# A feed-forward's first product by quarters with seven products, and its second product summed in PSUM

**Profile.** One profiled execution on the slowest core, in us unless ns is written; L12 is line 12 of the kernel. 1 busy time (PEld: TensorE's weight loads), 2 busy tenths in 40 slices (PEclk: granted clock), 3 DMA queues, 4 the chain that ended last, 5 costly groups with the idle time before them and its releaser, 6 DMA issues.

```text
span 3026.4 us, 33253 instructions
## 1 busy us (share of the span) xinstructions
PE 2947.1 (97%) x13509; PEld 2194.0 (72%) x13509; DVE 1355.7 (45%) x2010; ACT 636.8 (21%) x1063; POOL 1406.0 (46%) x818
## 2 busy tenths in 40 slices
PE   9999999899999999999999899999999999999997
PEld 5444457478888888888888556777777888887886
DVE  0599967746433236243416663212415432334223
ACT  1501046522100011111211462101113211111111
POOL 2000000056656657666677104445446666666665
PEclk9999999999999999999999999999999999999999
DMA  5011146143333333433433002332432333333332
GB/s 113 24 42 35 41 127 169 57 148 91 98 105 98 97 98 92 132 97 86 124 95 94 14 1 77 84 123 78 106 118 84 97 92 100 95 96 114 104 101 66
DMA packets 364919, 273.22 MB, mean 90 GB/s; under 512 B 14048, under 2 KB 334816, under 8 KB 364768
## 3 DMA queue, kind: packets, MB, share of 16 engines
q1 hardware_dynamic: 357568, 253.30, 29.1%
q10 hardware_dynamic: 4720, 10.68, 1.0%
q0 software_dynamic: 2480, 7.13, 0.9%
HBM read 262.59 MB, written 8.49 MB: 90 GB/s over the span
## 4 chain that ended last, share of the span: by engine, by line
PE 95%; DVE 2%; issue 2%; ACT 1%; DMA 0%; POOL 0%; ACTq 0%; DVEq 0%; POOLq 0%
PE PS L818 42%; PE PS L830 25%; PE PS L782 5%; PE PS L768 4%; PE PS L1056 4%; PE PS L449 3%; PE PS L916 2%; PE PS L467 2%; PE PS L487 2%; PE PS L1013 1%; PE PS L889 1%; PE PS L479 1%; PE PS L930 1%; DVE arena L557 1%; PE PS L745 1%
## 5 line engine op out<-in xcount | busy, mean ns | idle before, releaser
L1975 POOL TENSOR_SCALAR w_parts<-ring 128x1024 fp32r<-128x1024 f32 x382 | 425.8, 1115 | 1214.1 <-PE PS L830 382.3
L1978 POOL TENSOR_TENSOR w_parts<-ring,w_parts 128x1024 fp32r<-128x1024 f32 x382 | 943.4, 2470 | 31.9
L830 PE MATMUL PS<-w_parts,hid_high 128*128 128x512 f32 x1728 | 533.7, 390 | 6.3 <-issue 6.3
L818 PE MATMUL PS<-x1T_high,w_parts 128*128 128x512 f32 x1408 | 437.3, 389 | 0.0
L818 PE MATMUL PS<-hT_high,w_parts 128*128 128x512 f32 x1312 | 432.9, 405 | 2.2 <-POOL w_parts L1978 2.2
L830 PEld LDWEIGHTS PS<-w_parts,hid_high 128*128 128x128 f32 x1728 | 324.6, 188 | 76.3 <-issue 9.0
L830 PE MATMUL PS<-w_parts,hid_low 128*128 128x512 f32 x864 | 336.9, 390 | 0.0
L818 PE MATMUL PS<-h2T_high,w_parts 128*128 128x512 f32 x1024 | 321.1, 390 | 3.5 <-DVE h2T_low L1657 3.5
L818 PEld LDWEIGHTS PS<-x1T_high,w_parts 128*128 128x128 f32 x1408 | 264.3, 188 | 54.7
L818 PEld LDWEIGHTS PS<-hT_high,w_parts 128*128 128x128 f32 x1312 | 247.1, 188 | 64.3 <-issue 11.2
L818 PE MATMUL PS<-x1T_low,w_parts 128*128 128x512 f32 x704 | 273.9, 389 | 0.0
(11 more groups left out here) (266 smaller groups left out, 3744.5 us busy)
## 6 DMA issues: line engine op xcount, KB each, us to landing
ring<-in_w_ff SPq DMA_DIRECT2D x128, 512.0 KB, 3.8
ring<-in_w_in SPq DMA_DIRECT2D x112, 512.0 KB, 3.8
ring<-in_w_gu SPq DMA_DIRECT2D x88, 512.0 KB, 3.9
ring<-in_w_ada SPq DMA_DIRECT2D x48, 512.0 KB, 5.2
ring<-in_w_down SPq DMA_DIRECT2D x44, 512.0 KB, 3.6
ring<-in_w_out SPq DMA_DIRECT2D x32, 512.0 KB, 4.5
ring<-in_w_branch SPq DMA_DIRECT2D x16, 512.0 KB, 3.9
arena<-in_x SPq DMA_DIRECT2D x8, 512.0 KB, 6.2
```

Of the source, the lines that this page charges most:

```text
L818: mm = pe.matmul(PS[:, 2 * p + bank, :], w[:, q, k * P:(k + 1) * P], x[:, k, half_of(h)], start=(k == 0 and n == 0), stop=(k == KT - 1 and ...
L830: mm = pe.matmul(PS[:, 2 * p + half, :], x[:, k, at], w[:, q, half_of(half)], start=(first and n == 0), stop=(last and n == 2))
L1975: pool.tensor_scalar(w_high[:, q, :], ring[:, s, :], 1.0, 1.0, ALU.mult, ALU.mult).then_inc(weights_high, 1)
L1978: pool.tensor_tensor(w_low[:, q, :], ring[:, s, :], w_high[:, q, :].bitcast(F32), ALU.subtract).then_inc(weights_used[s], 1)
```

**Old kernel.**

| What | Value |
|---|---|
| time, median of three runs | 3028.52 us |
| span of the profiled execution | 3026.4 us |
| TensorE matmuls busy, of the span | 2947.1 us (97%), 13509 matmuls |
| GpSimd / VectorE / ScalarE busy | 1406.0 / 1355.7 / 636.8 us |
| granted TensorE clock, mean | 0.994 |
| first feed-forward, from its first to its last matmul, with the transposes after it | 718.7 to 1448.1 us |
| second feed-forward | 2304.4 to 3015.0 us |
| HBM read and written | 262.59 MB, 8.49 MB; 90 GB/s over the span |

**Computes.**

```python
D_MODEL, SEQ, FFN_HIDDEN, D_FF = 1024, 1024, 2816, 4096

# first block
gu = jnp.einsum('bsd,df->bsf', x, w_gu)
gate, up = gu[..., :FFN_HIDDEN], gu[..., FFN_HIDDEN:]
ffn = jnp.einsum('bsf,fd->bsd', jax.nn.silu(gate) * up, w_down)
return layer_norm(DEEPNORM_ALPHA * x + ffn, ln2_g, ln2_b)
...
# second block
h2 = rmsnorm(x, g_ff_pre) * (1.0 + scale_f[:, None]) + shift_f[:, None]
y2 = jnp.square(jax.nn.relu(h2 @ w_ff1)) @ w_ff2
return x + gate_f[:, None] * rmsnorm(y2, g_ff_post)
```

**Change tried.** In both feed-forwards a part of the hidden tiles is made as before ("plain": 4 of 22, 8 of 32). For the others the input is cut into two feature halves and two token halves, and a pair of weight column tiles (gate and up of one hidden tile, or two hidden tiles) into quarters of 512 x 128. Seven products of sums and differences of quarters (12 matmuls each) stand for the eight of before (8 matmul groups of 12). GpSimd makes four sums of weight quarters and seven low parts per group, ScalarE seven high parts; VectorE makes the sums of the input once, and adds up the products from PSUM in seven adds per group. All hidden tiles are stored to DRAM. When all are made, a second stage reads them back tile by tile, splits them, and adds all products of a token half in the eight PSUM banks. The input rows (x1, x3) are also stored to DRAM and read back, because their room is needed.

The diff, cut to its core:

```diff
+PLAIN1, PLAIN2 = 2, 4
+SEVENS1, SEVENS2 = FT - 2 * PLAIN1, (FFT - 2 * PLAIN2) // 2
...
+def ffn_order(plain, seven, out, down, turns, n_plain, n_seven, n_down, end):
+    order = [(plain, j) for j in range(n_plain)]
+    order += [(turns, i) for i in range(4, NB)]
+    order += [(plain, n_plain + j) for j in range(n_plain)]
+    order += [(seven, g) for g in range(n_seven)]
+    for h in range(2):
+        order += [(out, h)] + [(down, h * n_down + k) for k in range(n_down)]
+    return order + end
...
+        class Sevens:
+            def __init__(self, stage, g0, t0, n, x_high, x_low, t_high, t_low, temps, sums):
+                self.stage, self.n, self.sums = stage, n, sums
+                self.first, self.shared, self.c00, self.c01, self.c10, self.c11 = temps
+                b00, b10, b11 = ((slice(4 * r, 4 * r + 4), slice(512 * h, 512 * h + 512)) for r, h in ((0, 0), (1, 0), (1, 1)))
+                plain = [(x_high[:, k, at], x_low[:, k, at]) for k, at in (b00, b10, b11)]
+                t1, t2, t3, t4 = zip(t_high, t_low)
+                self.tokens = [plain[0], t2, t1, t3, plain[1], plain[2], t4]
+                self.g0, self.t0 = g0, t0
+                self.products, self.summed, self.split_high, self.split_low = products, weights_summed, half_high, half_low
+                self.first_kept, self.combined, self.taken = first_kept, combined, combined_taken
+            def quarters(self, g):
+                return [ring[:, L.slot(self.stage, g, c), 512 * h:512 * h + 512] for c in range(2) for h in range(2)]
+            def raw(self, n):
+                g, m = divmod(n, 7)
+                a00, a01, _, a11 = self.quarters(g)
+                s1, s2, s3, s4 = self.sums
+                return (a00, s2, s1, s3, a01, s4, a11)[m]
+            def part(self, n):
+                q, e = divmod(L.half(self.stage, n), 2)
+                return w_high[:, q, 512 * e:512 * e + 512], w_low[:, q, 512 * e:512 * e + 512]
+            def bank(self, n):
+                return (n + 6) % 8
+            def product(self, g, m):
+                return PS[:, self.bank(7 * g + m), :]
+            def bank_free(self, eng, n):
+                g, m = divmod(n, 7)
+                if m == 0:
+                    eng.wait_ge(self.first_kept, self.g0 + g + 1)
+                else:
+                    self.sums_here(eng, g, (0, 1, 4, 3, 5, 6, 7)[m])
+            def pair_free(self, eng, p):
+                for n in range(7 * self.n - 8, 7 * self.n):
+                    if self.bank(n) // 2 == p:
+                        self.bank_free(eng, n)
+            def pe(self, pe, t_before):
+                for n in range(7 * self.n):
+                    g, m = divmod(n, 7)
+                    pe.wait_ge(self.split_low, 7 * self.g0 + n + 1)
+                    if n >= 8:
+                        self.bank_free(pe, n - 8)
+                    elif n % 2 == 0:
+                        p = self.bank(n) // 2
+                        pe.wait_ge(psum_free[p], L.pairs_at[self.stage, 0][p])
+                    if g == 0 and m in (1, 2, 3, 6):
+                        pe.wait_ge(t_made, t_before + min(m, 4))
+                    high, low = self.part(n)
+                    x_high, x_low = self.tokens[m]
+                    for k in range(4):
+                        at = slice(k * P, (k + 1) * P)
+                        for i, (w, x) in enumerate(((high, x_high), (high, x_low), (low, x_high))):
+                            mm = pe.matmul(self.product(g, m), w[:, at], x[:, k, :],
+                                           start=(k == 0 and i == 0), stop=(k == 3 and i == 2))
+                    mm.then_inc(self.products, 1)
+            def keep_first(self, act, g):
+                self.after(act, g, 1)
+                if g:
+                    self.sums_here(act, g - 1, 5)
+                act.copy(self.first, self.product(g, 0)).then_inc(self.first_kept, 1)
+            def high(self, act, n):
+                if n >= 7 * self.n:
+                    return
+                g, m = divmod(n, 7)
+                part_here(act, L.halves[self.stage, n][1])
+                if m in (0, 4, 6):
+                    weights_here(act, self.stage, g, m // 5)
+                else:
+                    act.wait_ge(self.summed, 4 * (self.g0 + g) + {1: 2, 2: 1, 3: 3, 5: 4}[m])
+                act.copy(self.part(n)[0], self.raw(n)).then_inc(self.split_high, 1)
+            def pool(self, pool, g):
+                sums, splits = 4 * (self.g0 + g), 7 * self.g0
+                for c in range(2):
+                    weights_here(pool, self.stage, g, c)
+                if g:
+                    pool.wait_ge(self.split_low, splits + 7 * g)
+                a00, a01, a10, a11 = self.quarters(g)
+                s1, s2, s3, s4 = self.sums
+                pool.tensor_tensor(s1, a10, a11, ALU.add).then_inc(self.summed, 1)
+                pool.wait_ge(self.summed, sums + 1)
+                pool.tensor_tensor(s2, s1, a00, ALU.subtract).then_inc(self.summed, 1)
+                pool.tensor_tensor(s3, a00, a10, ALU.subtract).then_inc(self.summed, 1)
+                pool.wait_ge(self.summed, sums + 2)
+                pool.tensor_tensor(s4, a01, s2, ALU.subtract).then_inc(self.summed, 1)
+                for n in range(7 * g, 7 * g + 7):
+                    high, low = self.part(n)
+                    pool.wait_ge(self.split_high, splits + n + 1)
+                    pool.tensor_tensor(low, self.raw(n), high.bitcast(F32), ALU.subtract).then_inc(self.split_low, 1)
+            def after(self, eng, g, m):
+                eng.wait_ge(self.products, 7 * (self.g0 + g) + m)
+            def sums_here(self, eng, g, m):
+                eng.wait_ge(self.combined, 7 * (self.g0 + g) + m)
+            def taken_here(self, eng, n):
+                eng.wait_ge(self.taken, self.t0 + n)
+            def dve(self, dve, g, per_group):
+                def add(out, a, m):
+                    self.after(dve, g, m + 1)
+                    dve.tensor_tensor(out, a, self.product(g, m), ALU.add).then_inc(self.combined, 1)
+                dve.wait_ge(self.first_kept, self.g0 + g + 1)
+                add(self.shared, self.first, 1)
+                self.sums_here(dve, g, 1)
+                if g:
+                    self.taken_here(dve, per_group * g)
+                add(self.c01, self.shared, 2)
+                add(self.c10, self.shared, 3)
+                self.sums_here(dve, g, 3)
+                add(self.c11, self.c10, 2)
+                add(self.c00, self.first, 4)
+                add(self.c01, self.c01, 5)
+                self.sums_here(dve, g, 4)
+                add(self.c10, self.c10, 6)
+        class Down:
+            def __init__(self, stage, n0, sums, n_k, sevens, hidden, back, high, low):
+                self.stage, self.sums, self.n_k, self.sevens, self.hidden = stage, sums, n_k, sevens, hidden
+                self.back, self.high, self.low = back, high, low
+                self.n0, self.split_high, self.split_low = n0, hid_high, hid_low
+            def sp(self, sp, n, stored, value):
+                h, k = divmod(n, self.n_k)
+                self.sevens.after(sp, self.sevens.n - 1, 4)
+                if n >= 4:
+                    sp.wait_ge(self.split_low, self.n0 + n - 3)
+                sp.wait_ge(stored, value)
+                sp.dma_start(self.back[:, n % 4, :], self.hidden[k, :, half_of(h)]).then_inc(tile_moved[n % 4], 16)
+            def act(self, act, n):
+                act.wait_ge(tile_moved[n % 4], 16 * ((self.n0 + n) // 4 + 2))
+                if n >= 4:
+                    act.wait_ge(parts_used[L.part(self.stage, n - 4, 0)], L.part_uses(self.stage, n - 4, 0) + 1)
+                act.copy(self.high[:, n % 4, :], self.back[:, n % 4, :]).then_inc(self.split_high, 1)
+            def dve(self, dve, n):
+                dve.wait_ge(self.split_high, self.n0 + n + 1)
+                dve.tensor_tensor(self.low[:, n % 4, :], self.back[:, n % 4, :], self.high[:, n % 4, :].bitcast(F32),
+                                  ALU.subtract).then_inc(self.split_low, 1)
+            def pe(self, pe, h, between=None):
+                last = self.n_k - 1
+                def product(u, k):
+                    n = h * self.n_k + k
+                    return token_product(pe, L.pair(self.sums, h, u), L.part(self.stage, n, 0), self.high, self.low, n % 4,
+                                         slice(u * P, (u + 1) * P), k == 0, k == last)
+                def tile_here(k):
+                    n = h * self.n_k + k
+                    split_here(pe, self.stage, n, 0)
+                    pe.wait_ge(self.split_low, self.n0 + n + 1)
+                def tile_done(mm, k):
+                    mm.then_inc(parts_used[L.part(self.stage, h * self.n_k + k, 0)], 1)
+                for k in range(last - 1):
+                    tile_here(k)
+                    for u in range(4):
+                        if k == 0:
```

(311 more changed lines are left out.)

616 lines of the change are left out of this document (346 added, 270 removed).

**Effect.** The kernel now needs 1.5% less time.

The changed kernel takes 2981.21 us (median of four runs, 2979.81 to 2982.76); the kernel before took 3027.28 us beside it (four runs). The ratio is 0.9847, with a 95% interval of 0.9833 to 0.9861: 46 us, or 1.5%, faster.

The account below looks back on a forecast made before the run. The prediction took TensorE as the limit in both feed-forwards, busy 1429 of 1440 us. It summed 3028.5 - 82 (matmuls) + 21 (new waits) - 5 (tail) - 4 (old waits) = 2958 us, range 2940 to 2985.

Parts of the forecast that it names:

- The saving of 360 matmuls: Both feed-forwards: 30 groups each need 12 matmuls fewer, 0.227 us each, 82 us saved, with no steady wait expected.
- GpSimd's passes of 512 columns: Per group of seven products: four sums and seven low parts at 1.2 us, 13 us within the group's 19.0 us.
- The rival: Groups of seven: contention stretches GpSimd's passes to 2.2 us, 24 us per group, kernel near 3108 us; chance of slower 0.07.
- That the sums in PSUM bring nothing by themselves: Second products: summing in PSUM removes VectorE's adds, which were off the path; no term in the sum.
- The hand-over from sevens to second products: Each feed-forward: last group's finish, first cast and low part make six or seven passes of some 0.62 us, about 4 and 5 us.
- The change of token half: Second products: all eight banks stay taken until VectorE makes one more low part and the first eviction, 2 us each.
- The transposes of the second half in the second feed-forward: Second feed-forward, second half: VectorE makes low parts and differences one after another, some 8 us of new waits.
- The list of new waits: Both feed-forwards: changes to second products, changes of token half and the second half's transposes, together 21 us added.
- The tail: Last matmul to last VectorE pass, 10.5 us: loses a GpSimd pass and much queueing, 5 us less.
- Old waits of 4 us that go: The two feed-forward stretches: of 10.7 us without a matmul, 4 us were to go.

**Why the prediction held, and what it missed.**

The main cause of the measured outcome is the number of matmuls. TensorE was the limit before, at 0.227 us per matmul of 512 columns, and 360 fewer are worth 82 us; when the seventh product of each of the 30 groups was made twice, so that the count was that of before, the kernel took 3065.24 us, and 2978.27 us without this on the same chip, 87 us less. About 38 us are given back by new waits at the hand-overs between stages and by the half pace behind them, and the tail behind the last matmul gives 5 us more. By the spans of the two profiles 48 us remain, by the medians 46 us.

Point by point:

- The saving of 360 matmuls, 82 us, with no wait inside the groups: right. 1512 matmuls of the first feed-forward's groups took 342.72 us without a gap, and no wait lies in those of the second either. GpSimd's passes of 512 columns took 1.29 us where 1.2 was reckoned, 14 us of the 19 us that a group lasts. The rival, a group paced by GpSimd at 24 us, didn't come about.
- That the sums in PSUM bring nothing by themselves, since VectorE's adds were off the path: nothing speaks against it, but no run changed these sums alone. With the seventh product of each group made twice, so that the number of matmuls was that of before, all the rest of the change together cost 36 us.
- The hand-over from sevens to second products, said to cost about 4 and 5 us: mis-sized. The starts lie 6.8 and 5.4 us apart, and TensorE idles 6.4 and 5.0 us: the second was right, the first 2.4 us too small. The mechanism was as said: with the first two tiles cast and split ahead of the last group's final add, the kernel took 2965.44 us, 13 us less. What was too small in the first feed-forward are VectorE's two products of gate and up, reckoned at 0.6 us each, the price of ScalarE's cast; they took 3.69 us together, beside GpSimd splitting a weight chunk:

```profile
1158.06 0.69 DVE L558 TENSOR_TENSOR arena<-arena,PS 128x512 f32<-128x512 f32 x1 [2.10 <-PE PS L503]
...
1158.78 3.69 DVE L2155 TENSOR_TENSOR arena<-arena 128x512 f32<-128x512 f32 x2
1159.27 2.65 POOL L2459 TENSOR_TENSOR w_parts<-ring,w_parts 128x1024 fp32r<-128x1024 f32 x1
...
1162.87 2.18 ACT L594 CAST hid_high<-arena 128x512 fp32r<-128x512 f32 x4 [6.25 <-DVE arena L2155]
```

  This timeline of the kernel after shows the whole chain: the add from PSUM takes 0.69 us, the two products of two SBUF operands 1.88 us on average, and ScalarE's first cast stands behind them, 6.25 us idle. Of the 36 such products in this kernel, the 17 with no GpSimd instruction beside them took 0.68 us each, the 19 that overlapped one 0.94 to 2.82 us. The Trainium skill, page "SBUF — State Buffer", section "SBUF: two separate sides", has a pair of ports that GpSimd and a VectorE instruction with two SBUF inputs hold one at a time for a whole instruction. The trace agrees: the pass with one operand in PSUM keeps its 0.69 us (mean of 210), that with two in SBUF doesn't.
- The change of token half, 2 us each: right (2.1 us between the starts in both feed-forwards, 1.7 us of idle TensorE). A second wait of 2.2 us in the first feed-forward, for a low part that stands behind VectorE's work on the layer norm, was not seen.
- The transposes of the second half in the second feed-forward, 8 us: near. TensorE waits 1.2 us ahead of the transposes, 3.0 and 1.2 us ahead of low parts, 5.4 us in all, and 16 matmuls at half pace add 3.6 us.
- The list of new waits, 21 us in all, was meant to be whole: this step failed. It has nothing for the passage out of the first feed-forward. The eight banks hold sums until the end, so the four transposes for the next stage, which the kernel before made some steps earlier between matmuls, come one by one as VectorE empties a pair. The timeline of VectorE there, in the kernel after:

```profile
1412.47 1.21 DVE L2162 SCALAR_TENSOR_TENSOR arena<-arena,PS 128x1024 f32<-128x1024 f32 x1
1413.60 1.52 DVE L2072 TENSOR_SCALAR h_mid<-PS,misc 128x512 f32<-128x512 f32 x2
1415.04 1.81 DVE L2079 TENSOR_TENSOR hT_low<-h_mid,hT_high 128x1024 fp32r<-128x1024 f32 x1
1416.77 1.52 DVE L2072 TENSOR_SCALAR h_mid<-PS,misc 128x512 f32<-128x512 f32 x2
1418.21 3.06 DVE L2079 TENSOR_TENSOR hT_low<-h_mid,hT_high 128x1024 fp32r<-128x1024 f32 x2
```

  From 1409 us on eviction, shift and low part follow one another without a gap, 4 to 5 us for a pair, while TensorE hands over a pair every 3 to 4 us. The last transposes wait 1.35 us for an eviction, and the next stage's first product waits 6.44 us for the last low part; 12 matmuls at half pace behind it cost 2.6 us. This reading of the cause rests on the trace; no run moved VectorE's work there. At the start of the same feed-forward the pairs are freed only by ScalarE's extra copies, which costs 2.2 us.
- The clock was left out: this step was missing. The prediction took every matmul at 0.227 us. 65 ran at about 0.43 us, 14.0 us above the pace (1.6 us before). 512 columns in 0.43 us are 1.2 GHz, the lower of the two levels of the granted clock, 1.2 and 2.4 GHz: from 1421.4 to 1426.6 us, where 12 such matmuls run behind the wait of 6.44 us, it is 0.50, and over the groups of seven 1.00. When TensorE was given 26, 26 and 20 matmuls that nobody reads to fill three of the waits, the clock stayed at 1.00 in the windows around them (0.89, 0.90 and 0.95 without), and 4 starts were over 0.25 us after the one before instead of 24. The Trainium skill, page "TensorE: Matmul & The Clock Gate", section "What's actually happening", names the same two levels, and the idle or busy engine as what sets them; the granted clock here agrees.
- The tail, 5 us less: right (8.9 us for 14.0 us behind the last matmul). Old waits of 4 us that go: 6.3 us, all that TensorE waited ahead of second products before.

The time, 2981 us, lies 23 us above the 2958 us that were named, inside the range by 4 us: the sum was too low, and the width of the range took up the clock and the passage out of the first feed-forward, for which the sum has no term. By the spans of the two profiles the gap is 22 us: half pace (12 us), the passage out of the first feed-forward (8 us), the hand-overs (2 us more than said), two small waits that were not seen (4 us), less the transposes and old waits that were reckoned too dear (2 us each).

**What to carry to other kernels.**

When an engine is at its limit, instructions taken from it are worth their count times its pace; what has to be searched for are the waits where a stage that ran interleaved with its neighbours becomes a stage of its own, for there the next stage's first product may need something that another engine makes behind the old stage's last work (a mere reordering of that was worth 13 us here). Price such a wait of TensorE above its length, by the matmuls behind it that run at half the clock. Sums that fill all PSUM banks leave none for the transposes that used to run beside them.

**What the runs showed of the hardware.**

All waits in the feed-forwards but one were the same to a tenth of a microsecond in two profiles of one kernel, but the half pace behind them was not: 65 matmuls and 14.0 us in one, 47 and 10.4 us in the other. Of the two waits of 6.4 us, one was followed by 7 late starts in both profiles, the other by 12 in one and 9 in the other (starts over 0.25 us after the one before); behind a wait of 2.2 us the granted clock stayed at 1.00 in one profile and fell to 0.50 for 7 matmuls in the other. VectorE's products of two SBUF operands of 128 x 512 took 0.68 us with GpSimd idle and up to 2.82 us beside it, its adds of the same size with one operand in PSUM 0.69 us either way. The 1512 matmuls of the first feed-forward's groups kept 0.2267 us in a row. The Trainium skill, page "TensorE: Matmul & The Clock Gate", section "Wait — 56ns, not 53.3ns?", has 215.7 ns for 512 columns at the full clock and 426.7 ns at half. The half pace agrees (0.43 us); at the full clock these matmuls, of operands rounded for the fast float32 product, were 5% slower than that, and the measurement decides.
